# VectorE's order around the modulation sums in three phases, and band products over 128 partitions

### What is the reference?

```python
for i in range(DEPTH):
    sh1, sc1, g1, sh2, sc2, g2 = jnp.split((silu_c @ ada_w[i] + ada_b[i])[:, None, :], 6, axis=-1)
    h_lat = _modulate(_rmsnorm(x_lat, norm1_w[i]), sh1, sc1)
    if use_ret:      # layer 0: q, k, v, g projections, rotary keys, decayed scores times values
        y_lat, y_ctx = _retention_mixer(h_lat, h_ctx, ret_w_in[j], ret_log_decay[j], ret_gn_w[j],
                                        ret_w_out[j], row, col, not last)
    else:            # layer 1: mean over a window minus identity, then a map per group
        y_lat = _pool_mixer(h_lat, pool_w[j], pool_scale[j])
    x_lat = x_lat + g1 * y_lat
    x_lat = x_lat + g2 * _swiglu(_modulate(_rmsnorm(x_lat, norm2_w[i]), sh2, sc2), ffn_w_in[i], ffn_w_out[i])
return _rmsnorm(x_lat, final_norm_w)
```

### What does the change do?

In the key units, the sums of a unit now stand ahead of weighing the scores; two units have one tile fewer, and four of the last seven sums are placed between the last rotation and the last weighing (up to `EARLY * KD - LAST_SUMS`), three behind it. The last set of scores is computed behind gate tile 4 in place of tile 2. In the mixing, the first round with sums has 3 tiles in place of 8, and the last 5 sums move to the start of the values phase; the fold products move there from behind value panel 0 to behind panel 4. In the pooling, the rest operands are cleared to zero by GpSimd and the rest product runs over all 128 partitions in place of 17; the counts that its consumers wait for follow.

```diff
--- before.py
+++ after.py
@@ -88,8 +88,9 @@
 BLOCK = 32
 EARLY = 5
 LATE = PAIRS - EARLY
-UNIT_TILES = (0, 0, 1, 4, 1, 1, 2, 0) + (3, 3, 4, 3, 4, 3, 3, 3)
-MIX_TILES = (0, 8, 5, 5, 5, 5, 6, 6)
+UNIT_TILES = (0, 0, 1, 4, 1, 1, 2, 0) + (3, 3, 3, 3, 3, 3, 3, 3)
+MIX_TILES = (0, 3, 5, 5, 5, 5, 6, 6)
+LAST_SUMS = 3
 BACK_SQUARED = (0, 6, KD)
 BACK_MEAN = 2
 UNIT_SCALED = (0, 0, 0, 0, 3, 3, 2)
@@ -842,15 +843,16 @@
                         dve.wait_ge(back_rstd, 2)
                         for k in range(first_scaled[u], first_scaled[u + 1]):
                             scale(1, k)
-                    if u >= 3 and u % 2:
-                        weigh((u - 3) // 2)
                     c.ada.sum_to(dve, tiles_by[u + 1])
                     if u == UNITS // 2 - 1:
                         for k in range(KD):
                             split_h(1, k)
+                    if u >= 3 and u % 2:
+                        weigh((u - 3) // 2)
                 for u in range(UNITS - 2, UNITS):
                     rotate(u)
                     add_swapped(u)
+                c.ada.sum_to(dve, EARLY * KD - LAST_SUMS)
                 weigh(SCORE_SETS - 1)
                 c.ada.sum_to(dve, EARLY * KD)
 
@@ -980,7 +982,7 @@
                         mm = nc.tensor.matmul(ps[:, t % G_BANKS, 0:WIN], panels.tile(G0 + t, k), h[:, k, own],
                                               start=k == 0, stop=k == KD - 1)
                     mm.then_inc(panels.done, 1)
-                    if t == 2:
+                    if t == 4:
                         scores(SCORE_SETS - 1)
 
 
@@ -1209,6 +1211,7 @@
                         nc.vector.scalar_tensor_tensor(y[:, t, :], y[:, t, :], c.vecs[:, V_GN + t:V_GN + t + 1],
                                                        c.silu_g[:, t, :], ALU.mult, ALU.mult).then_inc(gated, 1)
 
+                c.late.sum_to(dve, LATE * KD)
                 sum_tiles(0)
                 dve.wait_ge(c.late.turned, EARLY + LATE + 1)
                 nc.vector.tensor_tensor(c.mod[:, 2 * KD:, 0], c.mod_columns, c.vecs[:, V_AB + 2 * KD:V_ALL], ALU.add
@@ -1257,18 +1260,17 @@
                         mm = nc.tensor.matmul(ps[:, t % Y_BANKS, 0:WIN], panels.tile(V0 + t, k), c.mixed[:, k, t // E, :],
                                               start=k == 0, stop=k == KD - 1)
                     mm.then_inc(panels.done, 1)
-                    if t == 0:
+                    if t > E and t % E == 0:
+                        mean(t // E - 1)
+                    if t > E and t % E == 3:
+                        variance(t // E - 1)
+                    if t == E:
                         pe.wait_ge(c.late.turned, EARLY + LATE)
                         folds = c.folded[:, :, :].rearrange("p n (j m) -> p m (n j)", m=P // BLOCK)
                         for m in range(P // BLOCK):
                             mm = nc.tensor.matmul(c.mod_columns, c.pick[:, (P // BLOCK - 1 - m) * BLOCK:][:, 0:P], folds[:, m, :],
                                                   start=m == 0, stop=m == P // BLOCK - 1)
                         mm.then_inc(c.late.turned, 1)
-                    if t > E and t % E == 0:
-                        mean(t // E - 1)
-                    if t > E and t % E == 3:
-                        variance(t // E - 1)
-                    if t == E:
                         mean(0)
                 for n, (m, half) in enumerate(OUT_ORDER):
                     i = O0 + n
@@ -1328,7 +1330,7 @@
         tiles = [g * GROUP + e for g in MAP_ORDER for e in range(GROUP)]
         silu, product, added = (sem(f"ffn_{s}") for s in ("silu", "product", "added"))
         prepared, summed = sem("pool_columns_unit_bands"), sem("pool_window_sums")
-        COLUMNS, UNITS = 3, 5
+        COLUMNS, CLEARED, UNITS = 3, 5, 10
         scaled, sq_added, z_mm = pool_norm.scaled, sem("pool_squares_added"), sem("pool_z_mm")
         z_copied, rest_copied = sem("pool_z_copied"), sem("pool_z_rest_copied")
         band_scaled, rest_scaled = sem("pool_band_scaled"), sem("pool_band_rest_scaled")
@@ -1374,6 +1376,7 @@
                 act.wait_ge(z_mm, 2 * KD - 1)
                 nc.scalar.activation(z[:, D // 2:], ps[:, Z_BANKS[1], :], ACT.Copy).then_inc(z_copied, 1)
                 act.wait_ge(z_mm, 2 * KD)
+                act.wait_ge(prepared, CLEARED)
                 nc.scalar.activation(z_rest[0:ROWS, D // 2:], ps[0:ROWS, REST_BANKS[1], :], ACT.Copy).then_inc(rest_copied, 1)
                 for i, m in enumerate(tiles):
                     act.wait_ge(pooled, i + 1)
@@ -1401,15 +1404,17 @@
 
                 nc.gpsimd.memset(x_sq[:, 0, n:n + 1], KD * (1.0 - EPS)).then_inc(prepared, 1)
                 nc.gpsimd.memset(x_sq[:, KD - 1, n:n + 1], 0.0).then_inc(prepared, 1)
+                nc.gpsimd.memset(z_rest[:, :], 0.0).then_inc(prepared, 1)
+                nc.gpsimd.memset(band_rest[:, :, :], 0.0).then_inc(prepared, 1)
                 nc.gpsimd.memset(unit[:, MAIN:], 0.0).then_inc(prepared, 1)
                 nc.gpsimd.tensor_copy(unit_rest[few, :], c.ident[few, REST:REST + 1].broadcast_to([ROWS, n])).then_inc(prepared, 1)
                 pool.wait_ge(c.pool_in, 3 * 16)
                 nc.gpsimd.tensor_tensor(unit[:, 0:MAIN], c.ident[:, :], c.mask[:, 0:MAIN], ALU.mult).then_inc(prepared, 1)
-                pool.wait_ge(prepared, COLUMNS + 2)
+                pool.wait_ge(prepared, CLEARED + 2)
                 nc.gpsimd.tensor_tensor(unit_rest[few, MAIN:], unit_rest[few, MAIN:], c.ident[few, 0:REST], ALU.add).then_inc(prepared, 1)
-                pool.wait_ge(prepared, COLUMNS + 4)
+                pool.wait_ge(prepared, CLEARED + 4)
                 nc.gpsimd.tensor_tensor(unit_rest[few, :], unit_rest[few, :], c.mask[few, :], ALU.mult).then_inc(prepared, 1)
-                pool.wait_ge(prepared, COLUMNS + UNITS)
+                pool.wait_ge(prepared, UNITS)
                 window_sums(every, unit, 0, band)
                 window_sums(few, unit_rest, 1, band_rest)
                 pool.wait_ge(summed, 4 * len(WINDOWS))
@@ -1443,8 +1448,9 @@
                     nc.vector.tensor_scalar(xg[:, m, 0:n], x[:, m, :], c.gain[:, 2, m:m + 1], None, ALU.mult).then_inc(scaled, 1)
                     if m == KD // 2 + 1:
                         dve.wait_ge(z_mm, KD)
+                        dve.wait_ge(prepared, CLEARED)
                         nc.vector.tensor_copy(z_rest[0:ROWS, 0:D // 2], ps[0:ROWS, REST_BANKS[0], :]).then_inc(rest_copied, 1)
-                dve.wait_ge(prepared, COLUMNS + UNITS + 2)
+                dve.wait_ge(prepared, UNITS + 2)
                 dve.wait_ge(pool_norm.rooted, 1)
                 nc.vector.reciprocal(rstd[:, 0:1], rms[:, 0:1]).then_inc(pool_norm.inverted, 1)
                 dve.wait_ge(pool_norm.inverted, 1)
@@ -1537,7 +1543,7 @@
                     nc.tensor.matmul(ps[:, m, 0:OWN], z[:, m * P:(m + 1) * P], band[:, g, :], start=True, stop=False)
                     if i == 0:
                         pe.wait_ge(rest_scaled, 1)
-                    nc.tensor.matmul(ps[:, m, 0:OWN], z_rest[0:ROWS, m * P:(m + 1) * P], band_rest[0:ROWS, g, :], start=False, stop=True
+                    nc.tensor.matmul(ps[:, m, 0:OWN], z_rest[:, m * P:(m + 1) * P], band_rest[:, g, :], start=False, stop=True
                                      ).then_inc(mapped, 1)
                 pe.wait_ge(pooled, 2)
                 keep_busy(nc, c, BUSY_BANK, 2)
```

### What did one profiled run look like?

How to read it: one execution, slowest core, us unless ns; L and a number is a source line. 1 busy time by engine, 2 the same in 40 slices (tenths; PEclk the granted TensorE clock), 3 DMA queues, 4 the chain that set the end, 5 groups by cost and what they waited for, 6 DMA issues and landing times. The chain is left out here.

```text
span 679.9 us, 10407 instructions; the slowest of 8 cores (663.8 to 679.9 us)
## 1 busy us (share of the span) xinstructions
PE 632.8 (93%) x4252; PEld 584.9 (86%) x4252; DVE 383.4 (56%) x557; ACT 230.1 (34%) x395; POOL 84.4 (12%) x128
## 2 busy tenths in 40 slices
PE   7999989999889889499999999999899999999995
PEld 5479989999889889499999999999889887788884
DVE  2756587988778561599935512000001114889995
ACT  2656633542111151112112103000130003888874
POOL 0000101102222012243200001500150001000000
PEclk9999979999889989799999999999999997999999
DMA  8998976759899949999948888998998877799950
GB/s 241 315 304 219 298 228 159 232 138 237 266 271 260 302 163 259 311 261 301 297 124 250 244 244 250 283 305 261 301 295 260 283 239 258 242 311 327 344 215 32
DMA packets 45984, 172.22 MB, mean 253 GB/s; under 512 B 5744, under 2 KB 7536, under 8 KB 40560
## 3 DMA queue, kind: packets, MB, share of 16 engines
q1 hardware_dynamic: 31696, 124.82, 58.5%
q0 software_dynamic: 11520, 41.95, 21.8%
q10 hardware_dynamic: 2720, 4.79, 2.6%
HBM read 166.22 MB, written 0.52 MB: 245 GB/s over the span
## 5 line engine op out<-in xcount | busy, mean ns | idle before, releaser
L1497 PE MATMUL ps<-ffn_h,raw 128*128 128x144 f32 x704 | 87.2, 286 | 4.8 <-DMA raw<-in_w_hidden 4.8
L1497 PEld LDWEIGHTS ps<-ffn_h,raw 128*128 128x128 f32 x704 | 86.5, 190 | 5.5 <-DMA raw<-in_w_hidden 5.5
L175 DVE TENSOR_TENSOR own_w_lo<-own_raw,own_w_hi 128x1024 fp32r<-128x1024 f32 x61 | 73.2, 1220 | 8.8 <-ACT own_w_hi L170 7.1
L170 ACT ACTIVATE own_w_hi<-own_raw 128x1024 fp32r<-128x1024 f32 x66 | 69.3, 1057 | 8.0 <-PE ps L1746 4.2
L954 PE MATMUL ps<-h_hi,w_key_hi 128*128 128x320 f32 x256 | 60.9, 320 | 3.0 <-DVE h_lo L665 2.1
L954 PE MATMUL ps<-h_lo,w_key_hi 128*128 128x320 f32 x256 | 59.3, 313 | 0.0
L954 PE MATMUL ps<-h_hi,w_key_lo 128*128 128x320 f32 x256 | 58.9, 312 | 0.0
L1102 PE MATMUL ps<-probs_hi,h_turned_hi 128*128 128x288 f32 x160 | 48.3, 302 | 10.0 <-issue 10.0
L1431 DVE TENSOR_TENSOR ffn_u<-ps,ffn_sa 128x144 f32<-128x144 f32 x22 | 6.8, 308 | 85.1 <-PE ps L1497 85.1
L226 DVE SCALAR_TENSOR_TENSOR late_sums<-late_ring,cs,late_sums 128x1024 f32<-128x1024 f32 x35 | 44.9, 1284 | 17.3 <-DMA late_ring<-in_ada_rest 15.2
L211 POOL DMA_DIRECT2D ada_ring<-in_ada_rest x40 | 29.0, 726 | 186.6 <-DVE ada_sums L226 95.3
(11 more groups left out here) (229 smaller groups left out, 1124.0 us busy)
## 6 DMA issues: line engine op xcount, KB each, us to landing
raw<-in_w_mix SPq DMA_DIRECT2D x72, 512.0 KB, 6.5
own_raw<-in_w_own SPq DMA_DIRECT2D x33, 1024.0 KB, 9.9
raw<-in_w_hidden SPq DMA_DIRECT2D x44, 512.0 KB, 5.8
ada_ring<-in_ada_rest POOLq DMA_DIRECT2D x40, 512.0 KB, 7.7
late_ring<-in_ada_rest POOLq DMA_DIRECT2D x40, 512.0 KB, 9.0
raw<-in_w_ffn_out SPq DMA_DIRECT2D x16, 512.0 KB, 5.7
first_halves<-in_ada_first SPq DMA_DIRECT2D x4, 1024.0 KB, 13.7
scratch<-keys ACTq DMA_DIRECT2D x32, 128.0 KB, 6.5
```

What stands on the lines that cost most here:

```text
L170: self.nc.scalar.activation(self.hi[:, p % SPLIT, :], self.raw(p), ACT.Copy).then_inc(self.high, 1)
L175: ops.tensor_tensor(self.lo[:, p % SPLIT, :], self.raw(p), self.hi[:, p % SPLIT, :], ALU.subtract).then_inc(done, 1)
L1497: mm = nc.tensor.matmul(ps[:, t % HID_BANKS, 0:n], panels.tile(first + t, k), h[:, k, :], start=k == 0, stop=k == KD - 1)
```

### How fast was the old version?

| what | before |
| --- | --- |
| time, median of 3 runs | 678.6 us (676.49 to 695.13) |
| profiled execution: its time, its span | 681.7 us, 679.9 us |
| spans of the eight cores | 663.8 to 679.9 us (core 7 the longest) |
| TensorE busy | 632.8 us, 93% |
| VectorE busy | 383.4 us, 56% |
| VectorE's 35 later sums after a first tile (line 226) | 44.9 us busy, 17.3 us idle before them, 15.2 us of it for a tile to land |
| the 20 score products of one set (line 881) | 2.72 us at the full clock; 4.07 us in the set at 195.20 us |
| TensorE's longest wait in the mixing rounds | 9.5 us on core 7, 4.6 us on core 0 (span 663.8 us) |
| DMA in 270 to 300, 300 to 340, 340 to 380 us (core 7) | busy 0.96, 0.96, 0.66 |

### What did the forecast say?

TensorE, busy 93% of the span, was taken as the bound, so only its waits could be won: 678.6 - 6.5 (mixing) - 5 (keys) - 1 (band products), about 666 us, 8 times in 10 between 658 and 674 us.

### Did it help?

Run time went down by 1.3%.

The changed kernel took 670.5 us (median of 4 runs, 667.37 to 672.82). In some executions, whatever the kernel, the cores of one die or both show a lower granted clock and a longer time (one of the three before took 695.13 us), and the ratios compare only the others. The ratio to the kernel before is 0.9869, 95% interval 0.9828 to 0.9910: about 8.9 us faster, with an interval of 6 to 12 us. The profiled execution took 667.37 us, and its cores' spans were 653.0 to 665.6 us.

A forecast was written before the change was run, and what follows sets the result against it.

The forecast's parts named there:

- No change beyond 2%: Whole kernel: a time within 2% of before, chance 0.54, against 0.43 for faster and 0.03 for slower by over 2%.
- 6.5 us for the mixing: Mixing: three sums ahead in place of eight remove TensorE's wait before the third round; phase ends near 336.5, not 343.7 us.
- 5 for the keys: Keys: sums ahead of weighing remove most waits for rotated keys and the low clock; last sums still end the phase; 5 us.
- 1 for the pooling products: Band products in the pooling: 128 rows take as long as 17; fuller products may keep the clock up, 1 us counted.
- the 9.5 us wait of TensorE: Mixing, ahead of the third round: TensorE waits for VectorE to make that round's low part; all 9.5 us was to go.
- VectorE's 35th sum: Mixing: the sum said to end the phase after the change, near 336.5 us where the phase ended at 343.7 us.
- 6.3 us of waits for rotated keys: Keys: TensorE's waits, most of which were to go, with the low clock behind them (20 score products 4.07 us, not 2.72).
- The way to a slower time: Values: postponed sums bound to transfers, waits for folds behind panel 4 and for the variance, late panels; 683 us.

### Why was the prediction right in its direction and wrong in its terms?

**The main cause.** The change made the kernel about 8.9 us faster (ratio to the kernel before 0.9869) through two of its parts. The padding of the second layer's pooling products (17 rows filled up to 128 with zeros) alone gave 0.9917, some 5.6 us, and the reordering in the keys alone 0.9924, some 5.1 us. The part in the mixing and the values alone gave 0.9988, nothing that can be measured. The product of the three is 0.983, and its distance from 0.9869 is within the intervals.

**The size and the place of the gain.** A gain of 12.6 us to 666 us was forecast, within a range of 658 to 674 us; 670.5 us were measured. No change beyond 2% was held likeliest (0.54), and the ratio lies within 2%, but clearly below 1. The terms were 6.5 us for the mixing, 5 for the keys and 1 for the pooling products. The first was far too large and the last far too small, and it is by luck that these two errors partly hid each other.

**The mixing: the step that failed.** The prediction read the 9.5 us wait of TensorE rightly: VectorE stood behind eight sums whose tiles had not landed, with three ahead of it the wait is gone, and all mixing products lie within 71 us on every core (76 to 81 us before). Then it took VectorE's 35th sum for the end of the phase, counted 6.5 us, and put the values that follow at no cost. The phase does not end with that sum. With the change VectorE was done with it at 323.7 us on core 7, TensorE at 324.7 us, and all stood until 330.4 us, when the last tile that GpSimd had asked for at 322.57 us had had time to land. Asking for the last three tiles one phase later, with all else as in the change, cut this wait from 4.7 to 7.4 us to 1.0 to 1.2 us on all eight cores. 3.2 to 5.9 us of it came back as a wait for the folds, so that the stage gained 0.9 us; the ratio to before was 0.9817.

The gap also cost clock, which the prediction had not counted: five value panels took 12.7 us behind it (granted clock 0.81 from 330 to 345 us) and 10.0 us without it (1.00), and the values as a whole went from 73.3 to 75.5 us.

On core 7 the first value product did come 6.5 us sooner after the first turn (96.6 us in place of 103.1), just what was counted. That is luck: reckoned from the first turn, VectorE was done 5.7 us earlier than the prediction had it, and the wait for GpSimd's tile took that back. Nor does core 7 stand for the others: the 9.5 us was the wait of the worst core in one execution, the others waited 3.9 to 8.2 us. For a median core the mixing became 4.0 us shorter and the values 2.2 us longer, 1.8 us in all. With this part alone the median core saved 2.7 us, and the time of the slowest core moved by 0.8 us, with an interval that reaches from 2.8 us faster to 1.2 us slower.

**The keys: right in size, and right that the last tiles bound it.** The prediction had TensorE lose its 6.3 us of waits for rotated keys and the low clock behind them, and the phase end with the last sums, 5 us in all. TensorE did lose them, and ended its own part of the phase some 14 to 16 us sooner when this part ran alone. 8 to 9 us of that did not last: its wait for the end of the phase grew from 2.5 to 10.7 us (medians), and the mixing began 5 to 8 us sooner, depending on which execution of the old keys phase it is set against. So the 5 us came out of two larger numbers that the prediction did not have. What it did not see is that the change itself made the end late. Two tiles fewer in the units leave two more sums behind the last rotation, so that the last three tiles are asked for together, while the other transfers go on. With the two tiles put back the wait was 4.1 us (in part because TensorE ended 2.1 us later) and the ratio 0.978; the cut of two tiles, taken for a relief, cost some 6 us, of which 3 to 4 us are seen at the start of the mixing. With the tiles cut and the order of weighing and sums left as it was, the kernel was slower than before, 1.0059: the order carries the part.

**The pooling products: a small term that was the largest.** The prediction said that products over 17 rows take as long as over 128, and that 2 us at most would come back from the clock. The listed durations do say so (0.48 us for the two passes of either). The starts do not: at the full clock the alternating products started 0.41 us apart, and 0.22 us apart once all had 128 rows. Over the 16 products that is 3 us. The clock fell among these products on all eight cores (to an average of 0.68 to 0.91 of full) and no longer does. Both together took the stage from 7.1 to 9.0 us down to 3.8 to 3.9 us, and the step behind it from 5.8 to 4.8 us. How the 5.6 us of the whole kernel split between the two was not measured by a run of its own; 3 us is worked out from the starts, and about 1 us of the 5.6, well inside its interval, is seen in no stage.

**The way to a slower time.** It had TensorE waiting for the folds behind value panel 4. With the change no such wait is listed; it came, with 3.2 to 5.9 us, only when the last tiles were asked for a phase later.

### What carries over to other kernels?

- When a wait is taken out of a phase, ask next which engine or transfer ends that phase, GpSimd's outstanding loads among them: here a wait of 4 to 9 us in the middle of a phase was traded for one of 5 to 7 us at its end.
- A ring of tiles is refilled by its consumer, so the last tile lands one transfer behind the sum that frees its slot, and later still when several are asked for at once: 12.1 to 13.2 us from the request to the sum for the last of three, 7.0 to 11.2 us for one by itself. Place the sums that free the last slots early, even where that delays something else by a tile.
- Read the starts of neighbouring products, not only their durations: 0.48 us for each of the two kinds told nothing, 0.41 against 0.22 us from start to start told 3 us.

### What did the runs show of the hardware?

Products that alternate between 17 and 128 rows start further apart than products of one height: 0.41 us from one to the next against 0.22 us, at 2.4 GHz, with the same columns. The Trainium skill says in "TensorEngine Tiling (Array Packing)", section "Key Properties", that changing the tiling mode drains TensorE. The wider spacing would fit that, but no trace here shows that the products over 17 rows run in another mode, and no run tells a change of mode from another cost of the 17 rows.

The clock of TensorE fell to 1.2 GHz during these products on every core before, while the engine was listed as busy (7.84 of 7.90 us on core 7), and stayed at 2.4 GHz when only the 17 rows were filled up to 128 with zeros.

A phase whose engines have all ended waited for a tile that GpSimd had asked for and nobody in the phase used: 4.7 to 7.4 us with it outstanding, 1.0 to 1.2 us without.
